# Delta rule in a two-layer hybrid backbone: last inversion level on 64x64 quarters without a mask, and the next unit's first level released earlier

## The chip, the core and the metric

One Trainium2 chip, one of its cores. TensorE (PE) multiplies, VectorE (DVE), ScalarE (ACT) and GpSimd (POOL) work on tensors, SyncE (SP) issues DMAs. The metric is the device time of one execution in microseconds; lower is better.

## The reference

Two layers, each: RMSNorm, one input projection, three token mixers (retention, differential attention, gated delta rule), a gated merge and output projection, RMSNorm, a product-key expert layer. 128 context tokens and 256 latent tokens, model width 1024, all in float32. The change touches the gated delta rule alone:

```python
a = jnp.where(strict, jnp.einsum('bhnid,bhnjd->bhnij', kb, k) * decay, 0.0)
t = lax.linalg.triangular_solve(a + eye, jnp.broadcast_to(eye, a.shape), left_side=True, lower=True)
u = t @ (v * beta[..., None])
w = t @ (kb * jnp.exp(g)[..., None])
...
u_new = u_c - w_c @ s
o = qg_c @ s + qk_c @ u_new
s = s * gl_c + jnp.swapaxes(kd_c, -1, -2) @ u_new
```

Eight heads of width 128, forward and backward in time. `t` is the inverse of a unit triangular matrix.

## The kernel before

Every layer runs the same stages, `stage_gdn` among them, once per layer (the loop over layers is one loop of two passes). In this stage the 128 tokens of one tile are one chunk, so each head has a 128x128 triangular matrix to invert. The work is cut into six **units**, (tile, direction) pairs in the order `GUNITS`: two of the context tile (units 0 and 1), then four of the two latent tiles (units 2 to 5; `latent(v)` is true). A unit handles the eight heads in two groups `hg` of four, and a group fills one [128, 4, 128] buffer or one PSUM bank.

**Inversion.** `n` runs over seven levels, doubling a block size from 1 to 64. Buffers by group: `MTS` the triangular matrix, `MOS` its part that belongs to the level, `TS` the inverse so far, `TTS` its transpose in the last level, `XSS` the intermediate product. Level 0 masks the matrix on POOL (L1406), transposes it on PE (L1469) and subtracts it from the identity on DVE (L1614). Levels 1 to 5 work on compacted halves: POOL mask L1403, PE L1441 (transposes) and L1444, ACT copy L1542, PE L1454, DVE subtraction L1621, DVE row copy L1593 into `TRC`. The last level (n = 6) does not: POOL masks the whole 128x512 (L1406), PE multiplies whole 128x128 blocks (`four`, L1433), ACT copies a whole bank (L1544), PE transposes `TS` (L1481), ACT copies that to `TTS` (L1548), PE multiplies whole blocks again (L1433), and DVE subtracts a whole bank (L1629).

**End of a unit** (I call it the tail). A latent unit first multiplies keys by the state on PE (L1502), and DVE forms the rest in `MOS` (L1643, L1644); a context unit copies the values into `MOS` (L1646). DVE scales keys into `TS` (L1647). PE applies the inverse (L1433 through `four`), DVE scales the result by beta into `XSS` (L1650). DVE then makes the second half of the next unit's matrices (`pairs`, L1584 to L1587), adds the outputs (L1659 or L1661, for latent units also L1663, L1664), and updates the state (L1667, L1668). Then comes the semaphore `tail`, once per group (L1673).

**What orders the work.** All is written out by hand: each engine has one in-order program, and counting semaphores tie them. POOL's level-0 mask of the next unit waits for `tail` of this one, since it writes `MOS`, which the tail uses. While unit v is inverted, the next unit's preparation is put between its levels: POOL scaled masks (L1385), PE `sums` (L1417) and `grams` (L1425, L1427) into banks 6 and 7, DVE `exponents` (L1574) and `pairs`.

```python
                                if n == 0:
                                    pool.wait_ge(s["pair"], ug(v, hg))
                                    if v:
                                        pool.wait_ge(s["tail"], ug(v - 1, hg))
```

## Time and profile before

| | us |
|---|---|
| median of 3 runs | 4626.7 (4624.5 to 4637.73) |
| the profiled execution, its own time | 4621.84 |
| its span | 4620.0 |
| stage_gdn, first layer, first PE instruction to the next stage's | 840.86 to 1131.60 |
| PE busy in the span | 3935.6 (85%) |
| DVE, POOL, ACT busy in the span | 2747.9 (59%), 1693.3 (37%), 1552.8 (34%) |

Two things lie outside the span and make 1.84 us with it. The busy shares are means over stages with different limits: in most of the span PE multiplies weights, while `stage_gdn` is a chain of short dependent instructions on four engines. A timeline row gives start, duration, engine, line, what is written and read, the count of merged instructions, and in brackets the engine's idle time just before with what ended it. PEld is the weight load of a matmul. One float32 matmul appears as two PE records. Trace times are from the start of the span; line numbers are those of the kernel before.

### The profile page before, as it was taken

The numbers are of one execution on the slowest core, as the hardware profiler recorded it, in microseconds if no ns is written. First come the engines' busy times: TensorE is split into PE (matmuls) and PEld (weight loads), VectorE is DVE, ScalarE is ACT, GpSimd is POOL, SyncE is SP. The second block draws the span as 40 slices with busy tenths as digits, with TensorE's granted clock in tenths as the row PEclk, the third lists the DMA queues.
The fourth block names the chain that finished last, engine by engine and source line by source line (L and its number), as shares of the span: only waits on it lengthen the run. The fifth ranks groups of instructions, "written<-read, shape, count | busy, mean of one in ns | idle before, by whom it ended". The sixth has DMA issues, their size and how long they took to land. (4 is left out here: it accounts for less than half of the span.)

```text
span 4620.0 us, 62027 instructions
## 1 busy us (share of the span) xinstructions
PE 3935.6 (85%) x20616; PEld 3269.5 (71%) x20616; DVE 2747.9 (59%) x5936; ACT 1552.8 (34%) x3206; POOL 1693.3 (37%) x1392
## 2 busy tenths in 40 slices
PE   5788798787889979999867887987877899799998
PEld 3567487566688868888645665875666888688876
DVE  3212646564268976668932135565643688766698
ACT  2334433222331282224423344332223313722244
POOL 2245154333433303344432441533433333043453
PEclk7899798897989999999978998988888999999999
DMA  5333232001328829999753332310012388399997
GB/s 199 120 119 111 92 116 78 6 6 37 123 96 302 319 103 352 354 351 370 295 181 119 119 120 101 111 65 5 6 55 106 106 324 294 121 357 353 356 372 275
DMA packets 335078, 819.39 MB, mean 177 GB/s; under 512 B 29548, under 2 KB 109500, under 8 KB 332732
## 3 DMA queue, kind: packets, MB, share of 16 engines
q1 hardware_dynamic: 258772, 530.74, 32.5%
q0 software_dynamic: 73728, 268.47, 15.5%
q10 hardware_dynamic: 2304, 16.78, 0.9%
q8 instruction: 142, 2.33, 0.2%
q14 instruction: 132, 1.08, 0.1%
HBM read 791.15 MB, written 24.74 MB: 177 GB/s over the span
## 5 line engine op out<-in xcount | busy, mean ns | idle before, releaser
L293 POOL TENSOR_TENSOR weight_ring_low<-weight_ring,weights_high 128x512 fp32r<-128x512 f32 x608 | 800.6, 1321 | 1271.2 <-ACT weights_high L265 1270.6
L2065 PE MATMUL bank<-work,weight_ring 128*128 128x256 f32 x4096 | 905.1, 379 | 1.6 <-ACT gates_z L2165 1.6
L2065 PEld LDWEIGHTS bank<-work,weight_ring 128*128 128x128 f32 x4096 | 777.1, 190 | 111.3 <-issue 1.9
L265 ACT ACTIVATE weights_high<-weight_ring 128x512 fp32r<-128x512 f32 x608 | 378.7, 631 | 800.8 <-PE bank L318 547.7
L317 PE MATMUL bank<-weights_high,h_features_high 128*128 128x512 f32 x960 | 385.2, 401 | 52.0 <-POOL weight_ring_low L293 34.1
L2081 PE MATMUL bank<-expert_low,expert_gates_split 128*128 128x512 f32 x1024 | 401.2, 392 | 0.0
L318 PE MATMUL bank<-weights_high,h_features_low 128*128 128x512 f32 x960 | 380.7, 397 | 0.0
L321 PE MATMUL bank<-weight_ring_low,h_features_high 128*128 128x512 f32 x960 | 380.2, 396 | 0.0
L317 PEld LDWEIGHTS bank<-weights_high,h_features_high 128*128 128x128 f32 x960 | 184.7, 192 | 105.3 <-POOL weight_ring_low L293 60.4
L2337 DVE TENSOR_TENSOR expert_gates_split<-work,expert_gates_split 128x256 fp32r<-128x256 f32 x256 | 108.8, 425 | 244.9 <-ACT expert_gates_split L2151 240.5
L2143 ACT ACTIVATE expert_high<-weight_ring 128x1024 fp32r<-128x1024 f32 x128 | 134.5, 1052 | 352.9 <-DMA weight_ring<-in_peer_v_dram 343.9
L334 PE MATMUL bank<-h_features_high,weights_high 128*128 128x384 f32 x640 | 219.9, 344 | 20.3 <-POOL weight_ring_low L293 10.1
L2080 PE MATMUL bank<-expert_high,expert_gates_split 128*128 128x512 f32 x512 | 216.1, 422 | 19.8 <-DVE expert_low L2331 15.2
L2081 PEld LDWEIGHTS bank<-expert_low,expert_gates_split 128*128 128x128 f32 x1024 | 193.6, 189 | 36.1
L2080 PE MATMUL bank<-h_features_high,expert_gates_split 128*128 128x512 f32 x512 | 214.1, 418 | 5.3 <-DVE expert_gates_split L2337 5.3
L335 PE MATMUL bank<-h_features_low,weights_high 128*128 128x384 f32 x640 | 217.4, 340 | 0.0
L338 PE MATMUL bank<-h_features_high,weight_ring_low 128*128 128x384 f32 x640 | 217.3, 339 | 0.0
L321 PEld LDWEIGHTS bank<-weight_ring_low,h_features_high 128*128 128x128 f32 x960 | 184.3, 192 | 39.6
L318 PEld LDWEIGHTS bank<-weights_high,h_features_low 128*128 128x128 f32 x960 | 184.7, 192 | 37.7
L2143 ACT ACTIVATE h_features_high<-weight_ring 128x1024 fp32r<-128x1024 f32 x128 | 134.6, 1052 | 219.5 <-DMA weight_ring<-in_peer_v_dram 204.1
L2134 ACT ACTIVATE work<-bank 128x512 f32<-128x512 f32 x128 | 75.3, 588 | 389.7 <-PE bank L2065 389.7
L2082 PE MATMUL bank<-expert_high,expert_gates_split 128*128 128x512 f32 x512 | 201.5, 393 | 0.0
(405 smaller groups left out, 8267.7 us busy)
## 6 DMA issues: line engine op xcount, KB each, us to landing
weight_ring<-in_peer_u_columns_dram SPq DMA_DIRECT2D x256, 512.0 KB, 6.3
weight_ring<-in_peer_v_dram SPq DMA_DIRECT2D x256, 512.0 KB, 5.7
weight_ring<-in_w_in_dram SPq DMA_DIRECT2D x208, 512.0 KB, 5.3
weight_ring<-in_w_mod_dram SPq DMA_DIRECT2D x32, 1024.0 KB, 5.2
weight_ring<-in_w_branch_dram SPq DMA_DIRECT2D x48, 512.0 KB, 6.7
weight_ring<-in_w_mod_dram SPq DMA_DIRECT2D x32, 512.0 KB, 6.1
weight_ring<-in_peer_wq_dram SPq DMA_DIRECT2D x32, 512.0 KB, 5.8
merged<-gate_matrix_rest SPq DMA_DIRECT2D x32, 512.0 KB, 8.4
```

Source lines behind the costliest of these rows:

```text
L265: nc.scalar.activation(WH[:, k % HIGHS, :], RW[:, j, k, :], ACT.Copy).then_inc(s["high"], 1)
L293: ops.tensor_tensor(RWL[:, j, k, :], RW[:, j, k, :], WH[:, k % HIGHS, :].bitcast(F32), ALU.subtract)\
L317: nc.tensor.matmul(PS[3 * j + t], xh[:, k, rows], WH[:, k % HIGHS, :], start=(k == 0), stop=False)
L318: mm = nc.tensor.matmul(PS[3 * j + t], xl[:, k, rows], WH[:, k % HIGHS, :], start=False, stop=False)
L321: mm = nc.tensor.matmul(PS[3 * j + t], xh[:, k, rows], RWL[:, j, k, :], start=False, stop=(k == KT - 1))
L334: nc.tensor.matmul(out, WH[:, k % HIGHS, cols], HTH[:, k, :], start=(k == 0), stop=False)
L335: mm = nc.tensor.matmul(out, WH[:, k % HIGHS, cols], HTL[:, k, :], start=False, stop=False)
L338: mm = nc.tensor.matmul(out, RWL[:, j, k, cols], HTH[:, k, :], start=False, stop=(k == KT - 1))
L2065: mm = nc.tensor.matmul(PS[4 + p % 2][:, b * DENSE:(b + 1) * DENSE], UR[:, q % RB, k * P:(k + 1) * P], HTF[:, k, :], start=(k == 0), stop= ...
L2080: nc.tensor.matmul(out, wh, hi[:, cs], start=(n == 0), stop=False)
L2081: nc.tensor.matmul(out, wh, lo[:, cs], start=False, stop=False)
L2143: nc.scalar.activation(VHI[n % 4], UR[:, q % RB, :], ACT.Copy).then_inc(s["v_high"], 1)
```

## The change

- **Last level.** No POOL mask at n = 6: `lv` is counted per unit over six levels (`masked`). PE reads a 64x64 quarter of `MTS` and one of `TS` for each head (`corner_first`), ACT copies [64, 4, 64], PE multiplies it with a quarter of the transposed inverse (`corner_second`), DVE subtracts [64, 4, 64]. The transposes of `TS` and their ACT copies stay whole.
- **Rest.** A context unit no longer copies the values; PE reads them where they lie (`values`), and does not wait for `r`. A latent unit forms the rest of both groups first, then scales the keys of both.
- **First level of the next unit.** POOL's mask waits for `un` (the inverse applied) in place of `tail`; PE transposes into banks 6 and 7 in place of 0 and 1, and so waits for `pair` of the second group; DVE reads banks 6 and 7. The output term that DVE kept in `MOS` goes into `TTS`.

```diff
+            def masked(v, n, hg):
+                return 2 * LAST * v + 2 * n + hg + 1
+            def quarter(x, part, col):
+                return x[64 * part:64 * part + 64, :, 64 * col:64 * col + 64]
+            def corner(n, part):
+                return PS[n][64 * part:64 * part + 64, 0:256].rearrange("p (h n) -> p h n", h=4)
...
-                        for n in range(LEVELS):
+                        for n in range(LAST):
...
                                     if v:
-                                        pool.wait_ge(s["tail"], ug(v - 1, hg))
+                                        pool.wait_ge(s["un"], ug(v - 1, hg))
...
+                    def corner_first(v, hg):
+                        b = changed_rows(v)
+                        m, x = quarter(MTS[v % 2][hg], 1 - b, b), quarter(TS[hg], 1 - b, 1 - b)
+                        for h in range(4):
+                            mm = nc.tensor.matmul(corner(hg, b)[:, h, :], m[:, h, :], x[:, h, :],
+                                                  start=True, stop=True, tile_position=(64 * (1 - b), 64 * b))
+                        mm.then_inc(s["xdone"], 1)
+                    def corner_second(v, hg):
+                        b = changed_rows(v)
+                        turned = quarter(TTS[hg], b, b)
+                        for h in range(4):
+                            mm = nc.tensor.matmul(corner(2 + hg, 1 - b)[:, h, :], XC[hg][b][:, h, :], turned[:, h, :],
+                                                  start=True, stop=True, tile_position=(64 * b, 64 * (1 - b)))
+                        mm.then_inc(s["ydone"], 1)
...
+                                    if hg == 0:
+                                        pe.wait_ge(s["pair"], ug(v, 1))
                                     for h in range(4):
-                                        mm = nc.tensor.transpose(PS[hg][:, h * P:(h + 1) * P], MOS[hg][:, h, :], ID)
+                                        mm = nc.tensor.transpose(PS[6 + hg][:, h * P:(h + 1) * P], MOS[hg][:, h, :], ID)
...
-                                    four(hg, MOS[hg], TS[hg]).then_inc(s["xdone"], 1)
+                                    corner_first(v, hg)
...
-                                        four(2 + hg, XSS[hg], TTS[hg]).then_inc(s["ydone"], 1)
+                                        corner_second(v, hg)
...
-                            pe.wait_ge(s["r"], ug(v, hg))
-                            four(2 + hg, TTS[hg], MOS[hg]).then_inc(s["un"], 1)
+                            if latent(v):
+                                pe.wait_ge(s["r"], ug(v - 2, hg))
+                            rest = MOS[hg] if latent(v) else values(t, hg)
+                            four(2 + hg, TTS[hg], rest).then_inc(s["un"], 1)
...
-                                    nc.scalar.activation(XSS[hg], bank(hg), ACT.Copy).then_inc(s["xcopy"], 1)
+                                    b = changed_rows(v)
+                                    nc.scalar.activation(XC[hg][b], corner(hg, b), ACT.Copy).then_inc(s["xcopy"], 1)
...
-                                    c.link(nc.vector.tensor_tensor(T, idb, bank(hg), ALU.subtract))
+                                    c.link(nc.vector.tensor_tensor(T, idb, bank(6 + hg), ALU.subtract))
...
-                                    nc.vector.tensor_tensor(TT, TT, bank(2 + hg), ALU.subtract).then_inc(s["updated"], 1)
+                                    b = changed_rows(v)
+                                    tt = quarter(TT, 1 - b, b)
+                                    nc.vector.tensor_tensor(tt, tt, corner(2 + hg, 1 - b), ALU.subtract)\
+                                        .then_inc(s["updated"], 1)
...
-                                nc.vector.tensor_tensor(MO, vv, MO, ALU.subtract).then_inc(s["r"], 1)
-                            else:
-                                nc.vector.tensor_copy(MO, vv).then_inc(s["r"], 1)
+                                nc.vector.tensor_tensor(MO, values(t, hg), MO, ALU.subtract).then_inc(s["r"], 1)
+                        for hg in range(2):
+                            kk = TMK[:, t, 1024 + hg * 512:1024 + hg * 512 + 512].rearrange("p (h n) -> p h n", h=4)
+                            dve.wait_ge(s["turned"], ug(v, hg))
                             nc.vector.tensor_tensor(TS[hg], kk, bl(EKD[:, t, gss[hg]], P), ALU.mult).then_inc(s["kd"], 1)
```

How the instructions stand, DVE at the end of unit 0, before (L1621 ends level 5, L1650 follows the inverse's use):

```order
L1621 TENSOR_TENSOR weight_ring<-weight_ring,bank 128x2x2x32 x4
L1629 TENSOR_TENSOR weight_ring<-weight_ring,bank 128x512 x2
L1646 COPY weight_ring<-work 128x512
L1647 TENSOR_TENSOR weight_ring<-work,small 128x512
L1650 TENSOR_TENSOR weight_ring<-bank,small 128x512 x2
```

and now:

```order
L1661 TENSOR_TENSOR weight_ring<-weight_ring,bank 128x2x2x32 x4
L1671 TENSOR_TENSOR weight_ring<-weight_ring,bank 64x4x64 x2
L1689 TENSOR_TENSOR weight_ring<-work,small 128x512 x2
L1692 TENSOR_TENSOR weight_ring<-bank,small 128x512 x2
L1624 TENSOR_TENSOR weight_ring<-weight_ring,triangles 128x512
```

The subtraction is on a quarter and the copy of the values is gone (it and the scaling stood twice, once per group). PE at the last level of unit 3, before (L1433 `four`, L1481 the transposes, L1502 keys by state):

```order
L1427 MATMUL bank<-work 128x128 x4
L1433 MATMUL bank<-weight_ring 128x128 x8
L1481 MATMUL bank<-triangles,weight_ring 128x128 x8
L1502 MATMUL bank<-gdn_states,work 128x128 x8
L1433 MATMUL bank<-weight_ring 128x128 x12
```

and now:

```order
L1443 MATMUL bank<-work 128x128 x4
L1480 MATMUL bank<-weight_ring 64x64 x8
L1518 MATMUL bank<-triangles,weight_ring 128x128 x8
L1489 MATMUL bank<-weight_ring 64x64 x8
L1539 MATMUL bank<-gdn_states,work 128x128 x8
L1449 MATMUL bank<-weight_ring 128x128 x12
```

The count of matmuls is the same and their place too; sixteen of them are 64x64. POOL from level 5 of one unit to level 1 of the next, before:

```order
L1403 TENSOR_TENSOR weight_ring<-weight_ring,layer_tables 128x256 x2
L1406 TENSOR_TENSOR weight_ring<-weight_ring,layer_tables 128x512 x4
L1403 TENSOR_TENSOR weight_ring<-weight_ring,layer_tables 128x256 x2
L1385 TENSOR_SCALAR weight_ring<-triangles,small 128x128 x4
L1403 TENSOR_TENSOR weight_ring<-weight_ring,layer_tables 128x256 x6
```

and now:

```order
L1419 TENSOR_TENSOR weight_ring<-weight_ring,layer_tables 128x256 x2
L1422 TENSOR_TENSOR weight_ring<-weight_ring,layer_tables 128x512 x2
L1419 TENSOR_TENSOR weight_ring<-weight_ring,layer_tables 128x256 x2
L1401 TENSOR_SCALAR weight_ring<-triangles,small 128x128 x4
L1419 TENSOR_TENSOR weight_ring<-weight_ring,layer_tables 128x256 x6
```

Two of the four whole masks between two units are gone; the next scaled masks (L1401) still follow the masks of level 1.

## Rows read from the trace of the kernel before

**Rows 1.** Windows: PE, PEld, DVE, ACT, POOL busy, granted clock, DMA share, GB/s.
```profile
890.00:927.20 37.20, 31.56 (x315) 25.75 (x315) 22.50 (x59) 9.31 (x18) 18.33 (x22) 1.00 0.06 16
1012.10:1061.10 49.00, 40.39 (x346) 32.26 (x345) 30.22 (x69) 8.11 (x16) 18.19 (x22) 0.86 0.00 1
1061.10:1110.10 49.00, 40.32 (x310) 33.75 (x309) 27.68 (x66) 11.00 (x32) 12.54 (x14) 0.69 0.00 1
1030.00:1035.00 5.00, 4.72 (x37) 3.65 (x38) 1.38 (x4) 0.98 (x2) 4.60 (x8) 0.50 0.01 2
```
**Rows 2.** Timeline, last level of unit 4: start, duration, engine, line.
```profile
1056.71 1.95 PE L1433 MATMUL bank<-weight_ring 128*128 128x128 f32 x16
1058.49 1.04 PE L1481 MATMUL bank<-triangles,weight_ring 128*128 128x128 f32 x8
1059.19 1.08 ACT L1548 ACTIVATE weight_ring<-bank 128x512 f32<-128x512 f32 x2
1059.92 2.02 PE L1433 MATMUL bank<-weight_ring 128*128 128x128 f32 x16 [0.39 <-ACT weight_ring L1548]
1061.09 0.69 DVE L1629 TENSOR_TENSOR weight_ring<-weight_ring,bank 128x512 f32<-128x512 f32 x1 [5.67 <-PE bank L1433]
1062.88 0.69 DVE L1643 TENSOR_TENSOR weight_ring<-bank,small 128x512 f32<-128x512 f32 x1 [0.20 <-PE bank L1502]
```
**Rows 3.** Timeline, level 5 of unit 0 and level 4 of unit 5.
```profile
882.12 0.32 PEld L1444 LDWEIGHTS bank<-weight_ring 128*64 128x64 f32 x8 [0.17 <-issue]
882.12 0.45 PE L1444 MATMUL bank<-weight_ring 128*64 128x64 f32 x8
882.62 0.49 ACT L1542 ACTIVATE weight_ring<-bank 128x384 f32<-128x384 f32 x1 [0.26 <-PE bank L1444]
1097.81 0.28 DVE L1621 TENSOR_TENSOR weight_ring<-weight_ring,bank 128x128 f32<-128x128 f32 x1
```
**Rows 4.** Timeline, tail of unit 0 and start of unit 1.
```profile
891.52 0.42 DVE L1646 COPY weight_ring<-work 128x512 f32<-128x512 f32 x1
...
892.09 5.89 PE L1433 MATMUL bank<-weight_ring 128*128 128x128 f32 x48 [1.21 <-DVE weight_ring L1646]
...
898.30 0.69 DVE L1659 COPY h_tokens<-bank 128x512 f32<-128x512 f32 x1 [0.18 <-DVE h_tokens L1659]
...
900.37 0.69 DVE L1614 TENSOR_TENSOR weight_ring<-triangles,bank 128x512 f32<-128x512 f32 x1 [1.38 <-PE bank L1469]
...
902.43 0.29 DVE L1593 COPY weight_ring<-weight_ring 128x256 f32<-128x256 f32 x1
```
**Rows 5.** Timeline, end of unit 3's tail and first levels of unit 4.
```profile
1026.62 0.66 PE L1469 MATMUL bank<-triangles,weight_ring 128*128 128x128 f32 x4 [2.54 <-POOL weight_ring L1406]
...
1028.73 0.69 DVE L1614 TENSOR_TENSOR weight_ring<-triangles,bank 128x512 f32<-128x512 f32 x1
1028.79 1.27 POOL L1406 TENSOR_TENSOR weight_ring<-weight_ring,layer_tables 128x512 f32<-128x512 f32 x1 [2.22 <-DVEq L1673]
1029.45 0.75 DVE L1593 COPY weight_ring<-weight_ring 128x256 f32<-128x256 f32 x1
...
1031.26 0.69 DVE L1614 TENSOR_TENSOR weight_ring<-triangles,bank 128x512 f32<-128x512 f32 x1 [1.06 <-PE bank L1469]
...
1032.44 0.66 PE L1441 MATMUL bank<-triangles,weight_ring 128*128 128x128 f32 x2 [0.17 <-DVE weight_ring L1593]
...
1034.83 0.49 DVE L1621 TENSOR_TENSOR weight_ring<-weight_ring,bank 128x128 f32<-128x128 f32 x2 [2.53 <-PE bank L1454]
```
**Rows 6.** Timeline, last level of unit 5.
```profile
1103.68 3.75 PE L1433 MATMUL bank<-weight_ring 128*128 128x128 f32 x16 [0.68 <-DVE weight_ring L1621]
...
1111.91 0.69 DVE L1643 TENSOR_TENSOR weight_ring<-bank,small 128x512 f32<-128x512 f32 x1 [0.20 <-PE bank L1502]
```
**Rows 7.** Timeline, level 3 of unit 4: POOL and DVE side by side.
```profile
1048.26 1.85 POOL L1403 TENSOR_TENSOR weight_ring<-weight_ring,layer_tables 128x256 f32<-128x256 f32 x2
1048.68 0.84 DVE L1587 TENSOR_TENSOR weight_ring<-weight_ring,small 128x512 f32<-128x512 f32 x1
```

More of the change, by code:

```diff
@@ L1654, in _ @@
                         for hg in range(2):
-                            MO = MOS[hg]
+                            REST = TTS[hg]
                             oo = H[:, t, hg * 512:hg * 512 + 512].rearrange("p (h n) -> p h n", h=4)
```

15 lines of the change are left out of this document (9 added, 6 removed).

## The prediction

> **What bounds the kernel now.** I read the windows unit by unit first, then the timeline of one last level, of one context tail, of one latent boundary and of the last unit. The windows say what kind of stage this is: in the 37.2 us of unit 1, PE is busy 31.56 us at a granted clock of 1.00, DVE 22.50 and POOL 18.33; in unit 5's 49.0 us PE is busy 40.32, but at 0.69 [rows 1]. No engine is full, DMA moves next to nothing. So time goes where one engine hands over to the next. A shorter operation pays only if it stands in that chain, and then its whole latency pays.
>
> Three chains matter. **Last level:** DVE stood idle 5.67 us before L1629 at 1061.09, while PE, ACT, PE passed work along from 1056.71 [rows 2]. **Context tail:** DVE runs without a gap from L1629 to the second L1659, then waits 1.38 us for the transposes of the next unit, which waited for a mask that waited for `tail` [rows 4]. **Latent boundary:** DVE is full until L1614 at 1028.73, so the first group loses nothing; the second group's mask starts only at 1028.79, its L1614 at 1031.26, and PE goes on at 1032.44 [rows 5].
>
> **The change, part by part.** I price one layer's six units and double it; both passes run the same program.
>
> *Last level, latent units 2 to 4.* Before: from the first multiplication (1056.71) to L1629 (1061.09) is 4.38 us [rows 2]. The POOL mask is removed, but nothing here waited for it: PE came from `grams`; I cost it at nothing. After, step by step: four small matmuls take 0.45 us [rows 3], two groups 0.90, and 0.17 us idle stands before such a row [rows 3]. The nearest shape is 128x64 weights, not 64x64; I take it as it is. The transposes follow, and the ACT copy starts 0.70 us after their start (1058.49 to 1059.19), PE's second multiplication 0.73 us after that (to 1059.92), DVE 1.17 us after that (to 1061.09) [rows 2]. Of the 1.17 a group of four large matmuls is 1.95 / 2 = 0.97; small, 0.45; so 0.65 is left. Sum: 0.17 + 0.90 + 0.70 + 0.73 + 0.65 = 3.15, a gain of 1.2. The ACT copies of a quarter run beside the transposes. From L1629 to L1643 are 1.79 us, ended by PE's L1502 [rows 2]; the second group's small matmuls shorten PE's way to it by 0.52, so L1643 comes 1.75 earlier. Bounds: 0.9, if ACT's copies (at most the 0.49 of 384 columns [rows 3]) are in the way of the transposed ones, and 2.2, if 64x64 weights also load in half the time.
>
> *Last level, unit 5.* Here the clock was low: L1433 took 3.75 us, not 1.95, and from 1103.68 to L1643 at 1111.91 are 8.23 us [rows 6]. With every PE term about doubled (0.33 + 1.8 + 1.15 + 0.73 + 1.1, then 1.7) I get 6.8, a gain of 1.4. Bounds 0.7 and 3.
>
> *Context tail, units 0 and 1.* The last level gains 1.2 as above. DVE then loses two copies of the values (0.42 us each [rows 4], pipelined a little less) and its two subtractions of 0.69 become about 0.4 (between the 0.28 of 128 columns [rows 3] and 0.69): 1.3 us earlier at L1650. PE's inverse application started at 892.09 on the copy's end [rows 4]; now it starts on the update and is through before L1650 wants it. Then L1614: it came 2.07 us after the second L1659 started, of which DVE needs 0.69 and its link 0.18 [rows 4]: 1.2 gained. PE's tail must be over by then: it ended at 892.09 + 5.89 = 897.98, before L1659, and moves along. The second group's L1593, 2.06 us after the first L1614, keeps 1.6 to 2.0 of DVE's own work: 0.2. The pieces 1.2 + 1.3 + 1.2 + 0.2 give 3.9; I take 4.0 per unit. Bounds 3 and 4.7.
>
> *Latent boundary, after units 2, 3 and 4.* DVE sets L1614 as before. But both masks, both transposes and level 1's masks are then done. The second L1614 comes right behind the first copy, at +0.95 instead of +2.53, and the PE pass of the first group starts at +1.05. It takes about 1.25 at the low clock (L1441 0.66 [rows 5] and the four small ones), then the second group's starts at +2.3; from there to L1621 were 2.39 (1032.44 to 1034.83) [rows 5]. So +4.7 instead of +6.1: 1.4. What I charge against it is the POOL work that moves into DVE's tail. L1593 took 0.75 us with L1406 beside it, and 0.29 without [rows 4, 5]; L1587 took 0.84 beside L1403 (which itself took 1.85) where its like take 0.69 [rows 7]. Two masks of each kind and four scaled masks now run beside L1663 to L1668. I charge 0.4 per boundary (bounds 0 and 1.8, four operations at 0.46 each): 1.0 net. The added wait of PE for `pair` has behind it the same transposes, which DVE cannot take up before its tail ends; in unit 0, which no tail precedes, it delays the first group's, but the second group's mask sets level 1 there anyway: nothing.
>
> The Trainium skill ("TensorEngine Tiling (Array Packing)", Key Properties) says that a change of tiling mode drains TensorE. The row shows 0.17 us before small matmuls; if each of the four changes of a last level cost that much, the sum would be 12 x 0.5 = 6 us less than mine. I keep one, since PE waits for ACT before the second multiplication anyway.
>
> **Sum.** A layer: units 0 and 1 give 2 x 4.0 = 8.0; units 2 to 4 give 3 x (1.75 + 1.0) = 8.25; unit 5 gives 1.4: 17.65. Twice: 35.3 us. Against the profiled execution's 4621.84 that is 4586.5; this one lies 4.9 under the median of the three runs, from which it would be 4591.4. I forecast **4588 us**. The bounds of the terms, all at once, are 2 x (6 + 3 x (0.9 - 0.4) + 0.7) = 16 and 2 x (9.4 + 3 x (2.2 + 1.4) + 3) = 46; they won't all fall on one side.
>
> **The rivals.** A measurement of this kernel tells about 0.3%, 14 us, from no change.
>
> *A, the clock is lower for longer.* PE idle before L1469 was broken by the first group's transposes: 2.54 us, then 0.66 of work, and the next reads show 0.50 in 1030 to 1035 [rows 1, 5]. Now the transposes stand at the end of the tail and PE has one long idle stretch (1024.1 to 1029.8 shifted, less 1.3 us of transposes, 4.4 us), and the large multiplications that preceded the tail are small. A level costs about 1.2 us more at the low clock (0.25 for each of the small groups, twice, and L1454's share). Mild form: sixteen more low levels, 19 us, gain 16: 4607. Strong form: the low clock from unit 1 to the end of unit 4 in both layers. Windows of 0.86 and 0.69 mean 28% and 62% of a unit at the low level, and unit 1's none; so of the 60 compacted levels perhaps 20 are low now; above 30 more the gain is gone, and 40 more plus the slower tails (8 x 2 us) give 64 - 35 = 29 us slower: 4654. For it: unit 5, with no filler work, stayed low for its whole inversion, 0.69 [rows 1]. Against: unit 1's window stayed at 1.00 [rows 1] though PE idled from 897.98 to the transposes that released L1614 at 900.37 [rows 4], and the filler stays in units 0 to 4. 12% mild, 3% strong.
>
> *B, POOL and DVE get in each other's way.* Rows 5 and 7 show the mechanism, a copy held 0.46 us, a multiplication 0.15. If in each of the ten boundaries four to six DVE operations of the tail are held for most of a POOL operation, 3 us each time, 30 of the 35 us go: 4620. Against: the multiplication lost only 0.15, and POOL's own rows stretch too (1.85), so it also yields. 5%. The Trainium skill ("SBUF — State Buffer", SBUF: two separate sides) has this as a rule: the read and write ports shared by VectorE and GpSimd are locked for a whole instruction, and a VectorE operation with two SBUF inputs takes part. L1593's row agrees with it.
>
> *C, the quarters bring nothing.* The whole-bank transposes and their ACT copies (1.08 us for two) remain, and if they set the last level, only the boundaries and the removed copies gain: 35 - 12 x 1.2 = 21: 4604. 8%.
>
> *D, the clock is better.* Shorter gaps at the context boundaries and earlier work keep the high clock; twenty levels at 1.2 us: 4566. 7%.
>
> **How the numbers follow.** Forecast 65%, A mild 12, A strong 3, B 5, C 8, D 7. Range 4570 to 4609: it holds the forecast with its bounds, mild A and C, and half of D. Faster by over 0.3%: the forecast, C, D and most of mild A, 0.90; within: B and the rest, 0.07; slower: 0.03.
>
> **What would show it.** Right: DVE's idle before the last level's subtraction falls from 5.67 to about 4.4; no L1646; the second L1614 of a latent unit comes within 1 us of the first; L1593 after it at 0.29; `stage_gdn` about 17.6 us shorter in each layer, everything else the same. Wrong: 5 us windows at 0.50 where they were 1.00 (A), DVE rows of the tail above 0.69 (B), the subtraction as late as before (C).

## The result and the profile after

The changed kernel takes 4616.3 us at the median (4608.8 to 4621.7), against 4626.7 of the kernel before: the ratio is 0.9974, 95% interval 0.9966 to 0.9982. That is 10 to 12 us faster where I had forecast 35 to 39; the measured time lies above my range, which ended at 4609. The profiled execution took 4609.86 us.

The page of the changed kernel:

```profile
span 4607.8 us, 61987 instructions
PE 3930.2 (85%) x20616; PEld 3260.0 (71%) x20616; DVE 2740.7 (59%) x5928; ACT 1549.3 (34%) x3206; POOL 1672.1 (36%) x1368
```

PE issues as many instructions as before and is busy 5 us less; POOL and DVE have 21 and 7 us less to do. No share of busy time says where 12 us went or why not 35, so I went by pieces. The windows of `stage_gdn`, both layers, first PE instruction to the next stage's (columns as in [rows 1]):

```profile
840.78:1124.86 284.08, 229.50 (x2001) 183.85 (x2001) 170.08 (x414) 61.05 (x154) 93.70 (x116) 0.82 0.02 5
3134.56:3418.66 284.10, 229.48 (x2000) 183.88 (x2001) 170.09 (x414) 61.05 (x154) 93.69 (x116) 0.82 0.02 5
```

and the same stage before:

```profile
840.86:1131.60 290.74, 231.73 (x2001) 188.36 (x2001) 173.76 (x418) 62.96 (x154) 106.06 (x128) 0.85 0.02 5
3140.35:3431.00 290.65, 232.49 (x2000) 188.56 (x2000) 173.78 (x418) 63.07 (x154) 106.09 (x128) 0.85 0.02 5
```

A layer's stage is 6.6 us shorter, where I had 17.65; twice that is 13.2 us, which is the whole difference of the two executions (12.0) and 1.2 us more. And the granted clock of the stage fell from 0.85 to 0.82. I cut the first layer's stage at the start of each unit's first level-0 subtraction and first last-level subtraction:

| piece of layer 1 | before | after | change | forecast |
|---|---|---|---|---|
| start to unit 0's last level | 49.16 | 49.05 | -0.1 | -1.2 |
| tail 0, tail 1 (context) | 10.35, 10.35 | 7.59, 7.84 | -5.3 | -5.6 |
| unit 1's levels | 26.79 at 1.00 | 31.31 at 0.78 | +4.5 | -1.2 |
| unit 2's levels | 27.22 at 1.00 | 26.07 at 1.00 | -1.15 | -1.2 |
| tails 2, 3, 4 (latent) | 16.66 each | 17.39, 17.38, 17.32 | +2.1 | -0.45 |
| unit 3's levels | 30.68 at 0.83 | 29.88 at 0.79 | -0.8 | -2.6 |
| unit 4's levels | 32.36 at 0.79 | 28.51 at 0.83 | -3.85 | -2.6 |
| unit 5's levels and what follows | 32.37 + 21.48 | 29.19 + 22.55 | -2.1 | -2.8 |

The pieces sum to -6.66 and -17.65. Two of them stand out, the clock in unit 1 and the latent tails. First what went as forecast, the last level of unit 3 (timeline; it answers to [rows 2]):

```profile
1006.72 1.14 PE L1480 MATMUL bank<-weight_ring 64*64 64x64 f32 x16
1007.43 0.84 ACT L1584 ACTIVATE weight_ring<-bank 64x256 f32<-64x256 f32 x2 [2.82 <-PE bank L1480]
1007.79 1.09 PE L1518 MATMUL bank<-triangles,weight_ring 128*128 128x128 f32 x8
1008.48 1.08 ACT L1588 ACTIVATE weight_ring<-bank 128x512 f32<-128x512 f32 x2 [0.21 <-PE bank L1518]
...
1009.23 1.13 PE L1489 MATMUL bank<-weight_ring 64*64 64x64 f32 x16 [0.34 <-ACT weight_ring L1588]
1009.91 0.91 DVE L1671 TENSOR_TENSOR weight_ring<-weight_ring,bank 64x256 f32<-64x256 f32 x2 [4.57 <-PE bank L1489]
...
1011.48 0.69 DVE L1684 TENSOR_TENSOR weight_ring<-bank,small 128x512 f32<-128x512 f32 x1 [0.66 <-PE bank L1539]
```

From the first multiplication to the subtraction are 3.19 us (1006.72 to 1009.91), not 4.38: 1.19 saved, of a forecast 1.2, and DVE's idle fell from 5.67 to 4.57 (forecast 4.4). Each step of the chain reads as forecast: 64x64 weights cost PE 1.14 us for the eight against 1.95; ACT's quarter copies, 0.84 for two, end before the transposed banks are ready. The rival in which the quarters bring nothing is out.

Now the latent tail that follows, continued from the same timeline (it ends where [rows 5] stand):

```profile
1013.54 0.69 DVE L1685 TENSOR_TENSOR weight_ring<-work,weight_ring 128x512 f32<-128x512 f32 x1
1014.14 2.35 DVE L1689 TENSOR_TENSOR weight_ring<-work,small 128x512 f32<-128x512 f32 x2
1014.32 1.63 POOL L1422 TENSOR_TENSOR weight_ring<-weight_ring,layer_tables 128x512 f32<-128x512 f32 x1 [14.35 <-PE bank L1449]
...
1016.42 1.28 DVE L1692 TENSOR_TENSOR weight_ring<-bank,small 128x512 f32<-128x512 f32 x2
...
1017.16 1.16 PE L1449 MATMUL bank<-weight_ring 128*128 128x128 f32 x8 [1.65 <-DVE weight_ring L1692]
...
1020.42 1.27 POOL L1422 TENSOR_TENSOR weight_ring<-weight_ring,layer_tables 128x512 f32<-128x512 f32 x1 [4.47 <-DVE weight_ring L1627]
...
1027.29 0.69 DVE L1654 TENSOR_TENSOR weight_ring<-triangles,bank 128x512 f32<-128x512 f32 x1
1028.01 0.29 DVE L1633 COPY weight_ring<-weight_ring 128x256 f32<-128x256 f32 x1
1028.22 0.68 DVE L1654 TENSOR_TENSOR weight_ring<-triangles,bank 128x512 f32<-128x512 f32 x1
...
1028.45 0.66 PE L1457 MATMUL bank<-triangles,weight_ring 128*128 128x128 f32 x2 [4.79 <-DVE weight_ring L1633]
...
1032.08 0.49 DVE L1661 TENSOR_TENSOR weight_ring<-weight_ring,bank 128x128 f32<-128x128 f32 x2 [2.85 <-PE bank L1470]
```

At its end the forecast holds: the second level-0 subtraction comes 0.93 us after the first (forecast 0.95, before 2.53), the copy is back at 0.29, and from the first subtraction to L1661 are 4.79 us (forecast 4.7, before 6.1). But in its middle the first level-0 mask, released by `un`, starts 0.18 us after DVE began the two key scalings. They take 2.35 us; two such take 1.28 to 1.29 elsewhere (L1690, L1695 below). POOL itself takes 1.63 and not 1.27. Then L1692 is late, and PE waits 1.65 us for it. The Trainium skill ("SBUF — State Buffer", SBUF: two separate sides) says that VectorE, in an operation with two SBUF inputs, and GpSimd exclude each other from a shared pair of ports for a whole instruction. The rows agree: the first L1689 would end at about 1014.8, and POOL's 1.63 us are its usual 1.27 counted back from 1015.95, that is from 1014.68. The second L1689 ends as if it had begun only when POOL was through, at 1015.95. L1692, with one input in PSUM, is not held where it runs beside the same mask in a context tail (1.27 for two at 891.86, the mask at 891.61).

The clock, in windows of 5 us over the end of tail 0 and unit 1; before:

```profile
895.00:900.00 5.00, 3.29 (x30) 3.10 (x29) 3.75 (x6) 1.19 (x2) 1.64 (x2) 1.00 0.05 16
900.00:905.00 5.00, 3.85 (x45) 2.62 (x42) 2.95 (x7) 0.98 (x2) 5.00 (x8) 1.00 0.31 89
905.00:910.00 5.00, 5.00 (x50) 3.79 (x51) 3.41 (x14) 1.50 (x3) 2.88 (x4) 1.00 0.01 3
910.00:915.00 5.00, 4.55 (x61) 3.43 (x60) 2.22 (x8) 1.41 (x3) 3.60 (x5) 1.00 0.00 0
```

and after:

```profile
895.00:900.00 5.00, 3.31 (x31) 2.58 (x31) 4.44 (x8) 0.98 (x3) 4.14 (x6) 1.00 0.36 104
900.00:905.00 5.00, 4.99 (x30) 3.24 (x30) 1.78 (x7) 0.88 (x2) 2.54 (x5) 0.56 0.02 4
905.00:910.00 5.00, 5.00 (x40) 4.22 (x40) 2.46 (x10) 1.50 (x3) 1.44 (x2) 0.50 0.00 0
910.00:915.00 5.00, 5.00 (x39) 4.15 (x40) 0.00 (x0) 0.74 (x2) 0.93 (x2) 0.57 0.00 0
```

Unit 1 ran wholly at the high level (2.4 GHz) before. Now 13.7 us of it are at 1.2 GHz (88, 100 and 86% of the last three windows), and its levels take 31.31 us instead of the 26.79 - 1.15 = 25.64 that unit 2 suggests: 5.7 us, in both layers alike.

### The profile page after: what moved, and what is told of

The parts are those of the page before. It is cut to its first block and busy times, and to the rows that moved or that the text cites. A ratio compares the mean times of both kernels' runs of the same rounds, so it can differ in the third digit from the quotient of the medians.

```text
span 4607.8 us, 61987 instructions
## 1 busy us (share of the span) xinstructions
PE 3930.2 (85%) x20616; PEld 3260.0 (71%) x20616; DVE 2740.7 (59%) x5928; ACT 1549.3 (34%) x3206; POOL 1672.1 (36%) x1368
```

## The experiments

I used two theories beside each other: the **collision** of the early mask with the key scalings, and the **clock**, which takes back what the units save. Every job ran the kernel before again on its chip (medians 4626.4 to 4631.0); a ratio is against those runs.

### The two halves of the change

`q_only` is the kernel before with the quarters and the mask-free last level alone; `f_only` has only the earlier first level. The third part, the dropped copy of the values and the later key scaling, is in neither and was not run alone.

Against the changed kernel, `q_only` takes back:

```diff
-                                        pool.wait_ge(s["un"], ug(v - 1, hg))
+                                        pool.wait_ge(s["tail"], ug(v - 1, hg))
...
-                                        mm = nc.tensor.transpose(PS[6 + hg][:, h * P:(h + 1) * P], MOS[hg][:, h, :], ID)
+                                        mm = nc.tensor.transpose(PS[hg][:, h * P:(h + 1) * P], MOS[hg][:, h, :], ID)
...
+                            else:
+                                nc.vector.tensor_copy(MO, vv).then_inc(s["r"], 1)
```

and against the kernel before, `f_only` changes:

```diff
-                                        pool.wait_ge(s["tail"], ug(v - 1, hg))
+                                        pool.wait_ge(s["un"], ug(v - 1, hg))
...
+                                        pe.wait_ge(s["pair"], ug(v, 1))
...
-                                c.mark(nc.vector.tensor_tensor(oo, oo, MO, ALU.add))
+                                c.mark(nc.vector.tensor_tensor(oo, oo, REST, ALU.add))
```

> The kernel before with the last level on quarters alone; masks of level 0, the copy of the values and the order of DVE's tail stay as before. Theory (the parts add, and the early mask's collision with DVE is what is lost): DVE's idle before the last level's subtraction 4.57 us instead of 5.67 in every unit at the high clock, subtraction 0.42 instead of 0.69, scaled keys at 0.69 each with nothing beside them; 12 units x 1.1 to 1.4 us = 13 to 17 us faster than before. Rival (the clock is what is lost: fewer PE columns in the last level let it fall): unit 1 shows 0.50 in its first levels as in the changed kernel, and the gain is 3 to 8 us.

> The kernel before with the early mask alone: level 0's mask is released by the inverse's application, transposes into banks 6 and 7, the output term in the other buffer; last level and the copy of the values as before. Theory (collision): the second of the latent tail's key scalings is held to about 1.7 us by POOL's mask beside it, so latent tails are about 1 us longer from the last subtraction to the next unit's first subtraction, and the second groups' level 0 comes 1.4 us earlier: 5 to 12 us faster than before. Rival (clock): unit 1 falls to 0.50 here too, and the gain is under 3 us.

Measured: `q_only` 4628.4 us, ratio 1.0004 (0.9993 to 1.0016). Its mean granted clock over ten executions is 0.9126; that of the kernel before in the job, over 26, is 0.9185. `f_only` 4630.9, ratio 1.0010 (1.0000 to 1.0019), clock 0.9156 against the same 0.9185. Neither half alone is faster, and both lose clock, `f_only` with all of the last level's large multiplications in place. In `q_only` the last level is shorter, yet the time is the same. The two passes of its profiled execution show why; unit 5's levels in the first layer and in the second, the same instructions:

```profile
1078.59:1101.40 22.81, 18.57 (x219) 14.16 (x220) 11.93 (x42) 10.40 (x32) 8.77 (x11) 0.89 0.00 1
...
3369.55:3400.36 30.81, 28.05 (x219) 22.14 (x220) 12.13 (x43) 10.69 (x32) 8.77 (x11) 0.50 0.00 1
```

22.81 us at 0.89 and 30.81 at 0.50: 8 us by the clock alone. From the first subtraction of unit 0 to the last of unit 5 the two passes take 241.5 and 250.5 us. In `f_only` the context tails are 9.15 instead of 10.35, the forecast's 1.2, but the latent ones 17.60 instead of 16.66: there the mask meets L1649, the line of the key scaling in that kernel, which takes 1.76 us for one. Its unit 1 shows a clock of 0.94, between the 1.00 of the kernel before and the 0.78 of the changed one.

**A repetition** of `q_only` and of the changed kernel on another chip:

> The changed kernel once more, on the same chip as the three below. So far: 21 us faster than the kernel before where the mean clock is equal, and 0.0036 below it in the mean clock, which took back 9 us. If that is a property of the kernel, both come again: 0.9970 to 0.9980 of the time before, mean clock lower by 0.002 to 0.004. If it was the chip or the day, the clock difference goes and the ratio falls to 0.995.

> The last level on quarters alone, once more. So far 15 us faster at equal mean clock, the mean clock lower by 0.006, and no gain. If the quarters lower the clock, again a ratio of 0.999 to 1.001 and the mean clock lower by 0.004 to 0.006; if that was chance, 0.9965 to 0.998.

Measured: 4614.1, ratio 0.9972 (0.9963 to 0.9982), clock 0.9149; and 4626.1, ratio 1.0000 (0.9991 to 1.0009), clock 0.9123. Both come back to within 2.5 us and the mean clocks to 0.0003. The changed kernel's clock was 0.9149 in its first eleven executions too. So the loss of clock belongs to the kernels, although where it falls varies from one execution to the next. Over the 102 executions of the kernel before in these jobs (mean clock 0.9180), the time goes with the mean clock by -2.7 us per 0.001. At the same clock of 0.917 such fits give 4631.6 for the kernel before, 4609.7 and 4608.5 for the changed one. That is 22 us of shorter chain; the clock, 0.0031 lower, takes 8 of them back. For `q_only` the fit gives 4615.4, 16 us shorter, and the clock, 0.0054 lower, takes back 15; its repetition, whose clocks (0.911 to 0.914) all lie below 0.917, gives 4623.3, only 8 us shorter, so this split is rough.

The traces show more sharply where the low clock lies. Between the first subtraction of unit 0 and the last of unit 5, both layers together, the time at 1.2 GHz (from the granted clock of these two stretches) is:

| kernel | us at 1.2 GHz |
|---|---|
| before | 128 |
| changed, its repetition | 146, 162 |
| q_only, its repetition | 160, 187 |
| f_only | 152 |
| kd_late (below) | 183 |
| q_paused2, q_twice (below) | 196, 124 |
| mask_early_half_busy (below) | 97 |

Outside these stretches it is 604 to 640 us in every one of them, 626 before. So the loss is in the stage that was changed.

### The collision

`kd_late` scales the keys of a latent unit after L1692 instead of before. `mask_early` computes the mask of the next unit's first group at the end of level 5, into a buffer of its own that is otherwise idle (`MSK`), so that it no longer falls beside the key scalings; the second group's mask stays in the tail.

The first moves these lines:

```diff
-                        for hg in range(2):
-                            kk = TMK[:, t, 1024 + hg * 512:1024 + hg * 512 + 512].rearrange("p (h n) -> p h n", h=4)
-                            dve.wait_ge(s["turned"], ug(v, hg))
-                            nc.vector.tensor_tensor(TS[hg], kk, bl(EKD[:, t, gss[hg]], P), ALU.mult).then_inc(s["kd"], 1)
+                        if not latent(v):
+                            scaled_keys()
...
                                 .then_inc(s["u"], 1)
+                        if latent(v):
+                            scaled_keys()
```

and the second adds, for POOL, while PE transposes `MSK` in place of `MOS`:

```diff
+                    def level0(v, hg):
+                        pool.wait_ge(s["pair"], ug(v, hg))
+                        nc.gpsimd.tensor_tensor(MSK[hg], MTS[v % 2][hg], bc(LVL[:, GUNITS[v][1], 0, :], 4), ALU.mult)\
+                            .then_inc(s["lv"], 1)
...
+                            if v + 1 < U and n == 5:
+                                level0(v + 1, 0)
```

> The changed kernel with the latent units' key scalings moved behind the two scalings by beta. Theory (collision): the two key scalings take 1.28 us instead of 2.35, from the last subtraction to the next unit's first are 16.2 to 16.5 us instead of 17.38, eight tails x 1 us = 8 us faster than the changed kernel. Rival (the mask then holds another DVE operation, or the state update waits for the keys): the same 17.4, no gain.

> The changed kernel with level 0's masks in two buffers of their own; the first group's mask of the next unit is made at the end of level 5's masks, the second group's in the tail as before. Theory (the port is what the mask takes from DVE): the two key scalings of a latent unit 1.28 us instead of 2.35, latent tails 16.3 us instead of 17.38, three a layer, 6 us faster than the changed kernel at the same mean clock. Rival (as with the key scalings put later, another DVE operation is held): 17.3 us again.

Measured: `kd_late` 4614.5, ratio 0.9975 (0.9965 to 0.9984), clock 0.9128: no different from the change in time. Its clock is 0.0057 below that of the kernel before in the same job, where the changed kernel's repetition is 0.0036 below, though PE does the same work. Its timeline in the same tail:

```profile
1018.12 0.69 DVE L1696 TENSOR_TENSOR weight_ring<-bank,small 128x512 f32<-128x512 f32 x1
1018.22 1.27 POOL L1422 TENSOR_TENSOR weight_ring<-weight_ring,layer_tables 128x512 f32<-128x512 f32 x1 [12.78 <-PE bank L1449]
...
1019.44 0.69 DVE L1696 TENSOR_TENSOR weight_ring<-bank,small 128x512 f32<-128x512 f32 x1 [0.63 <-PE bank L1449]
...
1020.05 1.28 DVE L1690 TENSOR_TENSOR weight_ring<-work,small 128x512 f32<-128x512 f32 x2
...
1025.29 2.55 POOL L1419 TENSOR_TENSOR weight_ring<-weight_ring,layer_tables 128x256 f32<-128x256 f32 x2
...
1025.82 1.32 DVE L1715 TENSOR_TENSOR gdn_states<-gdn_states,small 128x512 f32<-128x512 f32 x1
```

The mask now runs beside L1696, which reads PSUM, and neither is held; the key scalings take 1.28. But DVE waits 0.63 for PE in front of the second L1696, work that used to cover it having moved behind, and the masks of level 1 meet L1715: 1.32 instead of 0.68, while POOL takes 2.55. So a collision of the same kind stands at a new place. The tails are 17.69 at a clock of 0.90 to 0.94. Those of the changed kernel take 17.3 to 17.4 at 0.97 to 1.00, and 18.5 at 0.88 in its repetition, so a small gain may hide behind the lower clock here.

`mask_early`: 4606.7, ratio 0.9948 (0.9931 to 0.9965). The same place:

```profile
1015.23 1.29 DVE L1695 TENSOR_TENSOR weight_ring<-work,small 128x512 f32<-128x512 f32 x2
...
1016.43 1.28 DVE L1698 TENSOR_TENSOR weight_ring<-bank,small 128x512 f32<-128x512 f32 x2
...
1017.17 1.16 PE L1455 MATMUL bank<-weight_ring 128*128 128x128 f32 x8 [0.58 <-DVE weight_ring L1698]
```

The two scalings take 1.29, PE waits 0.58 instead of 1.65, and all six latent tails are 16.24 to 16.31: 1.07 less each, exactly what L1689 was held. Six of them are 6.4 us, of the 7 to 10 that the medians differ by (11 to 12 by the ratios, with four executions of `mask_early`). The collision is shown.

### The clock

`fill` repeats the transposes of level 0 (the same result again) in units 3 to 5, to keep PE at work in its idle stretch. `last_unit_busy` has eight unused multiplications per level in unit 5, where no next unit is prepared; `both` adds them to `mask_early`. `first_wide` makes the first multiplication of the last level whole again, and `q_first_wide` does so in `q_only`.

`fill`:

```diff
-                                    for h in range(4):
-                                        mm = nc.tensor.transpose(PS[6 + hg][:, h * P:(h + 1) * P], MOS[hg][:, h, :], ID)
+                                    for _ in range(4 if v >= 3 else 1):
+                                        for h in range(4):
+                                            mm = nc.tensor.transpose(PS[6 + hg][:, h * P:(h + 1) * P], MOS[hg][:, h, :], ID)
```

`last_unit_busy` and `both`:

```diff
+                            if v + 1 == U and 0 < n < LAST:
+                                for h in range(8):
+                                    nc.tensor.matmul(PS[6 + h // 4][:, h % 4 * P:(h % 4 + 1) * P], KQT[:, 8 + h, ts_],
+                                                     KQT[:, h, ts_], start=True, stop=True)
```

`first_wide` and `q_first_wide`:

```diff
-                                    corner_first(v, hg)
+                                    four(hg, MTS[v % 2][hg], TS[hg]).then_inc(s["xdone"], 1)
...
-                                    nc.scalar.activation(XC[hg][b], corner(hg, b), ACT.Copy).then_inc(s["xcopy"], 1)
+                                    nc.scalar.activation(XC[hg][b], quarter(bank(hg), b, 1 - b), ACT.Copy).then_inc(s["xcopy"], 1)
```

> The changed kernel with the level 0 transposes of units 3, 4 and 5 issued four times over, into the idle time of PE before the next unit's first compacted level (4.79 us idle in the changed kernel, about 1.5 left). The result is the same. Theory (an idle PE lets the clock fall, and that costs): 5 us windows at 1.00 instead of 0.50 over levels 1 and 2 of units 3 to 5, each level about 1.2 us shorter where it was low, 3 to 6 us per unit in the six units, 15 to 35 us faster than the changed kernel. Rival (the clock in the stage does not follow that idle time): windows at 0.50 as before and no gain, or 2 us slower.

> The changed kernel, and PE multiplies eight more 128x128 blocks after each of levels 1 to 5 of the last unit, into banks 6 and 7, where nobody reads them. The result is the same. Theory (the clock follows how much PE does in the levels): the last unit's levels show 1.00 for most of their time instead of 0.53, and take 20 to 24 us instead of 29.2, with the added multiplications in them; mean clock of the run up by 0.003 or more, 8 to 16 us faster. Rival (the clock there is low for another reason): 0.50 still, and the levels 33 to 36 us, 8 to 12 us slower.

> The early mask and the busy last unit together. If both theories hold the gains add: 14 to 22 us faster than the changed kernel, 24 to 32 faster than the kernel before. If either rival holds, its part is missing.

> The changed kernel with the last level's first multiplication on whole 128x128 blocks again, without a mask (the unused quarters hold nothing that is read), everything else on quarters. The result is the same. Theory (quarters take work from PE and so lower the clock): mean clock of the runs 0.916 to 0.918 instead of 0.915, the last level 0.5 us longer per unit (12 x 0.5 = 6 us), so 3 us slower to 3 us faster than the changed kernel. Rival (the width of these multiplications does not move the clock): the mean clock as in the changed kernel, and 6 us slower.

> The quarters-only kernel with its first multiplication on whole blocks, without a mask. Theory (the narrow multiplications lower the clock): the mean clock 0.002 to 0.004 above the quarters-only kernel beside it, levels 0.5 us longer at equal clock, so 0 to 5 us faster than it. Rival (width does not matter): the same mean clock and 6 us slower than it.

Measured:

| kernel | median us | ratio | mean clock | clock of the kernel before, same job |
|---|---|---|---|---|
| fill | 4609.9 | 0.9954 (0.9928 to 0.9981) | 0.9168 | 0.9185 |
| last_unit_busy | 4621.9 | 0.9973 (0.9962 to 0.9983) | 0.9193 | 0.9172 |
| both | 4603.3 | 0.9942 (0.9926 to 0.9959) | 0.9220 | 0.9172 |
| first_wide | 4620.3 | 0.9975 (0.9966 to 0.9985) | 0.9156 | 0.9172 |
| q_first_wide | 4634.7 | 1.0014 (1.0003 to 1.0025) | 0.9140 | 0.9185 |

`fill` is inconclusive: its five executions spread from 4591 to 4621, and in its profiled one the levels of units 3 and 4 take 29.5 each, against 29.9 and 28.5 in the changed kernel. `last_unit_busy` does bring unit 5's clock back, from 0.53 to 0.89, but its levels take 30.25 and 30.89 us, against 29.19: I had not charged the multiplications themselves, which stand in PE's chain. It gained clock and no time. Beside `q_only` in the same job, the widened first multiplication costs 8.6 us and raises the mean clock by 0.0017, of the 0.0062 that was lost there. `first_wide` ran in another job than the changed kernel, so it is compared through the kernel before: the time is the same (0.9975 against 0.9972 and 0.9974), the clock 0.0016 below it instead of 0.0036. Making half of the work wide again gives back a quarter to a half of the clock, and no time.

The next pair follows from the size that was off in `last_unit_busy`: half as many multiplications, with `mask_early`, and the same with the transposes issued three times in units 3 to 5.

```diff
                             if v + 1 == U and 0 < n < LAST:
-                                for h in range(8):
+                                for h in range(4):
```

and, in `best_fill` besides:

```diff
+                                    for _ in range(3 if v >= 3 else 1):
```

> The early mask, and four instead of eight added blocks after each of levels 1 to 5 of the last unit. With eight the clock came back (0.89) and the levels took 30.2 us instead of 29.2: the added work ate the gain. With four: if the clock comes back with half the work, the levels take 25 to 27 us, 5 to 8 us faster than the early mask alone; if it stays low, 32 to 33 us and 6 us slower.

> The early mask, the half-busy last unit, and level 0's transposes of units 3 to 5 three times over. If PE's idle time before latent units is what costs the clock there, mean clock up by 0.002 or more over the kernel without it (0.0033 above the kernel before it) and 5 to 10 us faster, ratio 0.992 to 0.993; if not, 0.994 to 0.996.

Measured: 4597.8 us (4593.9 to 4605.5), ratio 0.9944 (0.9931 to 0.9957), clock 0.9218; and 4610.2, 0.9953 (0.9936 to 0.9971). The filling of PE's idle before level 0 gives nothing; in its trace the latent tails are 16.88 to 16.89 instead of 16.24 to 16.32, and unit 5's levels 28.2 instead of 25.7. Half the extra work does what all of it did to the clock and costs less; two windows in unit 5's levels, in the changed kernel:

```profile
1085.00:1090.00 5.00, 4.85 (x45) 3.79 (x44) 1.73 (x7) 3.31 (x18) 1.73 (x3) 0.50 0.01 3
1090.00:1095.00 5.00, 4.85 (x44) 3.68 (x42) 1.56 (x6) 2.55 (x5) 0.72 (x1) 0.50 0.00 0
```

and with four multiplications per level:

```profile
1085.00:1090.00 5.00, 5.00 (x59) 4.26 (x60) 2.88 (x13) 4.60 (x20) 1.59 (x3) 1.00 0.00 0
1090.00:1095.00 5.00, 5.00 (x64) 4.18 (x62) 2.63 (x12) 1.36 (x4) 0.00 (x0) 1.00 0.01 3
```

Unit 5's levels take 25.69 in both layers, 3.5 us less than in the changed kernel. This version beats both kernels, the one before by 26 (from the ratio) to 29 us (from the medians); that it also beats `mask_early`, whose interval overlaps with its own, the medians don't settle, only unit 5's rows speak for it. It costs PE forty multiplications whose results nobody reads.

### Work or timing

What in the quarters lowers the clock: that PE has less to do, or that a unit is shorter and its parts fall elsewhere? `q_paused2` gives `q_only` its old length without the work, by two unused ScalarE copies ahead of each quarter copy. `q_twice` gives both back, by issuing each group of small multiplications twice.

```diff
+                                    for spare in range(2):
+                                        junk = XSS[hg].rearrange("p h n -> p (h n)")[64 * (1 - b):64 * (1 - b) + 64,
+                                                                                     256 * spare:256 * spare + 256]
+                                        nc.scalar.activation(junk, PS[hg][64 * b:64 * b + 64, 0:256], ACT.Copy)
                                     nc.scalar.activation(XC[hg][b], corner(hg, b), ACT.Copy).then_inc(s["xcopy"], 1)
```

and in `corner_first` and `corner_second` of `q_twice`:

```diff
-                        for h in range(4):
+                        for h in (0, 1, 2, 3) * 2:
```

> The quarters alone, with ScalarE given two further copies of 64x256 per group ahead of each real one, into a part of the buffer that nothing reads: four of 0.38 us less 0.21 of slack, so the second multiplication comes 1.3 us later and a last level is about as long as in the kernel before, while PE still does the small multiplications only. Theory 'less PE work': the mean clock stays at the 0.912 of q_only and the time is 4626 plus 12 x 1.3 = 4642. Theory 'timing' (a unit as long as before meets the clock as before did): the clock returns to 0.917 to 0.919 and the time to about 4631 plus or minus 4.

> The quarters alone, with each group of small multiplications issued twice (the same product again), so PE is as busy in the last level as before and about as late, while ACT and DVE move quarters. Theory 'less PE work': the clock returns to 0.917 to 0.919, the time is about 4628 plus or minus 4 (last level 0.3 us shorter than before at most). Theory 'timing' says the same here if the length of the unit is what counts; so together with the paused kernel: both return = timing, this one alone = work, neither = neither theory holds and the mean clock is not set by the last level's PE work or length.

Measured: `q_paused2` 4643.6, ratio 1.0029 (1.0019 to 1.0039), clock 0.9105; `q_twice` 4638.9, ratio 1.0018 (1.0007 to 1.0029), clock 0.9165, with 0.918 for the kernel before beside them. The pause does restore the length: DVE's idle before the last level's subtraction is 5.49 to 5.65 us at the high clock (5.67 before, 4.57 in `q_only`). With the old length and the small work the clock stays down, and the time is the 4642 that this theory gave; with the work given back it is 0.0011 below the kernel before in the same job, where `q_only` was 0.0059 and 0.0062 below. So what `q_only` loses is mostly by the work: 2.3 us of small multiplications in a last level (1.14 + 1.13) where 4.0 us of large ones stood (1.95 + 2.02). It is not the only thing that moves the clock: `f_only`, with all of that work, lost 0.0029; the two halves together (0.0036) lose less than `q_only` alone; and `kd_late`, the changed kernel with DVE reordered, is 0.0057 below the kernel before. That is timing, and no run here takes it apart. In `q_paused2`'s profiled execution even the first two tails run at a clock of 0.71, where the changed kernel's show 1.00. `q_twice` came out 11 us over its figure. Of that, 3 to 4 are the clock it still lacks. Its last level is 0.3 us longer than before (idle 5.97 instead of 5.67), not shorter, which makes 3 in the ten last levels ahead of unit 5's. And 3.4 are six latent tails of 16.90 instead of 16.66 and two last units whose levels take 33.37 instead of 32.37.

## Why the prediction was wrong, point by point

**Last level, units 2 to 4: right to the subtraction, a little off behind.** 1.19 us for 1.2. From the subtraction to the next operation (L1684) it gained 0.22 and not 0.52, so 1.41 for 1.75. The 0.17 us of idle that I put before the small multiplications is not there: none stands before L1480 or L1518, and the only idle of the chain, 0.34 before L1489, is a wait for ACT. The eight multiplications take longer than I had instead (1.07 us to L1518, for 0.90 + 0.17), so the sum came out.

**Context tails: right.** 4.0 forecast per unit, last level and tail; 1.19 + 2.76 and 1.19 + 2.51 measured. Here the mask starts 0.95 us after the key scalings, at 891.61 against 890.66, when the second of them already runs. DVE takes its usual 1.28 for the two and POOL 1.46 instead of 1.27; what is left of the mask stands beside L1692 with its PSUM input:

```profile
890.66 1.28 DVE L1689 TENSOR_TENSOR weight_ring<-work,small 128x512 f32<-128x512 f32 x2
891.61 1.46 POOL L1422 TENSOR_TENSOR weight_ring<-weight_ring,layer_tables 128x512 f32<-128x512 f32 x1 [10.14 <-PE bank L1449]
891.86 1.27 DVE L1692 TENSOR_TENSOR weight_ring<-bank,small 128x512 f32<-128x512 f32 x2
```

**First level of a latent unit: right.** 1.31 us for 1.4, by the steps named.

**Latent tails: the charge was mis-sized and stood in the wrong place.** I charged 0.4 us per boundary for POOL beside L1663 to L1668, within 0 to 1.8. It was 1.07, at L1689, 13 us ahead of the level-0 subtraction; of the operations I had named, the row of one (L1706) shows 0.76 for 0.69. I had moved the mask to `un` without asking which DVE operation runs then. The row for it was in the view ([rows 7] has the same pair of operand kinds; L1593, which the prediction set beside the rule of two SBUF inputs, is a copy with one), but there the hold was 0.15 and I took it as small. How long DVE is held depends on which of the two is first, and on how much of POOL's operation is then left. Against the forecast this is 0.85 us in each of six tails, 5 us. Rival B had the mechanism right, the place and the count wrong.

**Unit 5: the term was mis-sized.** From its first multiplication to L1684 are 7.80 us (1097.37 to 1105.17) against 8.23 [rows 6]: 0.43, not 1.4. Before, the clock was back by the second multiplication (2.02 us, against 3.75 for the first). Now the second small one still takes 1.97, and L1539 3.17 instead of 1.95. To the subtraction the sum held (4.94 for 5.11); the step behind it, put at 1.7, took 2.86. The low stretch is about as long in both traces, 1077.2 to 1107.9 and 1074.7 to 1105.4, but now it reaches to the end of the last level. That the large multiplications had ended it before is possible and not shown. The rows after:

```profile
1097.37 1.97 PE L1480 MATMUL bank<-weight_ring 64*64 64x64 f32 x16 [0.59 <-DVE weight_ring L1661]
...
1101.16 1.97 PE L1489 MATMUL bank<-weight_ring 64*64 64x64 f32 x16
...
1102.31 0.42 DVE L1671 TENSOR_TENSOR weight_ring<-weight_ring,bank 64x256 f32<-64x256 f32 x1 [2.66 <-PE bank L1489]
1103.06 3.17 PE L1539 MATMUL bank<-gdn_states,work 128*128 128x128 f32 x16
...
1105.17 0.69 DVE L1684 TENSOR_TENSOR weight_ring<-bank,small 128x512 f32<-128x512 f32 x1 [1.58 <-PE bank L1539]
```

**The clock: the step that failed.** The forecast took the clock of each unit as given and put 15% on rival A. It came true in a mild form, with other units than I had thought: unit 1, not the units after the long idle stretches. In the profiled execution it makes 5.7 us in unit 1, 1.8 in unit 3 and about 1 at the stage's start per layer, less what units 4 and 5 gain. The start (0.50 in each window from 845 to 865, where before two windows had 0.65 and 0.69) varies between executions of every kernel here, and no changed instruction had run by then, so I don't put it on the change. My evidence against A, unit 1's window at 1.00 in spite of idle time before it, was one execution of a program with large multiplications in the last level and the late mask. Unit 1 is back at 1.00 in `q_twice`, whose PE work is restored, and at 0.94 in `f_only`, where only the mask is early: both parts of the change moved it, the smaller work more.

**The added wait for `pair`: right at nothing.** In unit 0 the first group's subtraction comes 2.2 us later, but the second group's only 0.89 later, and 0.87 of that is already there when its matrices are formed, from the low clock at the start.

**The sum.** Forecast 35.3; in the two profiled executions the stage gave 13.3. Of the missing 22, 16 are the differences in the start, the levels and unit 5, most of which go with the clock (twice 8.1), 5 the latent tails, and under 1 the context tails. Over many executions the lower clock costs less, 8 us by the fit, while at an equal clock the change gives 22: of the 13 that this is under my 35, the tails are 6, unit 5's last level perhaps 2, and some 5 stay unexplained. A mean clock over 4.6 ms is a coarse measure of what a stage of 0.28 ms loses.

What stays open, beside those 5 us: why executions of the same program meet the low clock in different units, how the timing of the units moves the clock (`f_only`, `kd_late`), and why `fill` had no clear effect.

## What to carry to other kernels

A change that takes work from TensorE inside a dependent chain can lower its clock for the rest of the chain, and so can one that only moves when operations start; price it by the same stretch at either level, and try how few unread multiplications bring the clock back (here four per level shortened the unit by 3.5 us, eight lengthened it by 1.1 to 1.7). When a wait is moved earlier, list what the other engines run at the new time, and look at operand kinds: GpSimd beside a VectorE operation with two SBUF inputs held VectorE for up to 1.07 us here, beside one with a PSUM input not at all. Compare the mean clocks of many executions before blaming or crediting a step.

## What the runs showed of the hardware

- The same instructions take 241.5 or 250.5 us in two passes of one execution, with 65 and 95 us of them at 1.2 GHz (`q_only`).
- In a chain that hands over between engines, a us at 1.2 GHz costs 0.3 to 0.4 us: 13.7 us of it in unit 1 lengthened its levels by 5.7, and 30 more us of it between the two passes above cost 9.0.
- In unit 5 the records show PE busy 4.85 of 5 us at a granted clock of 0.50, and the clock stays there for 30.7 us; four more 128x128 multiplications per level took the mean clock of the unit's levels from 0.53 to 0.87.
- VectorE was held 1.07 us beside a GpSimd operation of 1.27, which itself took 1.63 (L1689, L1422), and 0.64 in L1715 of `kd_late`, where two GpSimd operations took 2.55 instead of 1.63.
